# Weaving memory keys and values, queries, cross attention and projection into one order of units, and issuing self-attention scores and values in pairs of slots

### What is the reference?

```python
D_MODEL = 1024; SEQ = 2048; DEC_SEQ = 64; N_MEM = 256; N_MEM_HEADS = 4; MEM_HEAD_DIM = 256

def diff_attend(q, k, v, qpos, kpos, lam, mask):      # 4 heads, two maps of 64 each
    kk = k.reshape(k.shape[:3] + (2, HEAD_DIM))
    s = jnp.einsum('bqhme,bkhme->bhmqk', q, kk) * (HEAD_DIM ** -0.5)
    dist = jnp.abs(qpos[:, None] - kpos[None, :])
    s = s - alibi_slopes()[None, :, None, None, None] * dist
    if mask is not None:
        s = jnp.where(mask, s, -jnp.inf)
    p = jax.nn.softmax(s, axis=-1)
    w = p[:, :, 0] - lam * p[:, :, 1]
    return jnp.einsum('bhqk,bkhv->bqhv', w, v)

def mem_kv(mem, g_mem, w_ck, w_cv):
    m = rmsnorm(mem, g_mem)
    mk = (m @ w_ck).reshape(bsz, N_MEM, N_MEM_HEADS, MEM_HEAD_DIM)
    mv = (m @ w_cv).reshape(bsz, N_MEM, N_MEM_HEADS, MEM_HEAD_DIM)
    return mk, mv                                     # both are outputs too

def cross_attend(h, g_cross, w_cq, w_co, mk, mv):
    q = (rmsnorm(h, g_cross) @ w_cq).reshape(bsz, L, N_MEM_HEADS, MEM_HEAD_DIM)
    s = jnp.einsum('bqhd,bkhd->bhqk', q, mk) * (MEM_HEAD_DIM ** -0.5)
    p = jax.nn.softmax(s, axis=-1)
    o = jnp.einsum('bhqk,bkhd->bqhd', p, mv).reshape(bsz, L, D_MODEL)
    return o @ w_co

hp = hp + merge_groups(yp_ssm, yp_att, w_out)         # projection 2
mkp, mvp = mem_kv(mem_prompt, g_mem, w_ck, w_cv)
hp = hp + cross_attend(hp, g_cross, w_cq, w_co, mkp, mvp)   # projection 3
xp = ffn_half(hp, g_ffn2, w_ffn2_gu, w_ffn2_d)
```

### What was edited?

1. Self-attention: TensorE issues the scores of two slots and then the values that belonged to both steps.
2. The second buffer of `nt` moves off the staging tile of the S5 states, and VectorE's wait for their store, ahead of the first two groups, goes with it.
3. The feature-major product for the prompt's memory keys is dropped; the token-major result is cast and transposed on TensorE (48 transposes in all for three memories; 32 before).
4. Memory, queries, cross attention and projection 3 follow one plan of units, the same for TensorE, ScalarE and VectorE: memory tiles stand among the query tiles, an iteration of cross attention (one head, both halves) has two query or projection tiles around it, in its last eight iterations (64 columns wide) one.
5. The FFN's norms for two blocks take their squares in tiles of their own during the projection; the second reciprocal root has its own tile (`rsf`). Weights of projection 3 load earlier, the cached keys into the place of the query weights.

```diff
--- before.py
+++ after.py
...
-        self.nt = [at("nt%d" % i, o, 768) for i, o in enumerate((25280, 43488))]
-        self.od = [at("od%d" % i, o, 384) for i, o in enumerate((26048, 29768, 44736))]
+        self.nt = [at("nt%d" % i, o, 768) for i, o in enumerate((25280, 44736))]
+        self.od = [at("od%d" % i, o, 384) for i, o in enumerate((26048, 29768, 43488))]
...
-        self.mkT = [at("mkT%d" % i, 17856 + 1024 * i, 2048, BF16) for i in range(3)]
-        self.mvt = [at("mvt%d" % i, o, 2048, BF16) for i, o in enumerate((20928, 35008, 36032))]
-        self.ckraw = [at("ckraw%d" % i, 37056 + 1024 * i, 2048, BF16) for i in range(2)]
-        self.cwo = [at("cwo%d" % i, 39232 + 2048 * i, 4096, BF16) for i in range(2)]
-        self.cp = [at("cp%d" % i, o, 512, BF16) for i, o in enumerate((45504, 45760, 50368))]
-        self.cR = [at("cR%d" % i, 43328 + 512 * i, 512) for i in range(2)]
+        self.mkT = [at("mkT%d" % i, o, 2048, BF16) for i, o in enumerate((52032, 35008, 36032))]
+        self.mvt = [at("mvt%d" % i, o, 2048, BF16) for i, o in enumerate((41408, 37056, 38080))]
+        self.kraw = at("kraw", 45504, 1024, BF16)
+        self.ckraw = [at("ckraw%d" % i, 17856 + 1024 * i, 2048, BF16) for i in range(2)]
+        self.cwo = [at("cwo%d" % i, o, 4096, BF16) for i, o in enumerate((39360, 42432))]
+        self.cp = [at("cp%d" % i, o, 512, BF16) for i, o in enumerate((45504, 45760, 39104, 50368))]
+        self.cR = [at("cR%d" % i, 44480 + 512 * i, 512) for i in range(2)]
...
-        self.pe_proj(e, 2)
-        self.pe_queries(e)
-        self.pe_mem(e)
+        self.pe_proj(e)
...
-    OWN = {("f", 1, 0), ("f", 1, 1), ("m", 1024), ("m", 1536), ("m", 2048), ("c", 1536)}
+    OWN = {("f", 1, 0), ("f", 1, 1), ("m", 1024), ("m", 1536), ("m", 2048), ("c", 1536), ("f", 2, 0), ("f", 2, 1)}
...
         if f == 2:
-            G["c_pv"].wait_ge(e, 47)
+            G["c_pv"].wait_ge(e, 23)
...
-        if f == 2:
-            for (b, c0, c1) in self.ffn_blocks(0):
-                G["p_res"].wait_ge(e, (3, 7, b))
-                self.act_norm(e, ("f", f, b), lambda kc: self.h(kc, c0, c1), c1 - c0)
...
-        for n in range(N + self.STEPS):
+
+        def turn(n):
             use = seven.get(n)
-            if use and use[0] == "keys":
-                self.pe_keys(e, use[1], use[2], before)
-            if n < N:
-                self.pe_scores(e, n, order[n])
-            for k in values.get(n, []):
-                self.pe_values(e, k, order)
             if use and use[0] == "fold":
                 self.pe_sample_fold(e, use[1], before)
             if use and use[0] == "turn" and use[1:] != self.LAST:
                 self.pe_attn_turn(e, use[1], use[2], before)
-            if n == glu:
-                self.pe_s5_glu(e)
+
+        for n0 in range(0, N + self.STEPS, 2):
+            for n in (n0, n0 + 1):
+                use = seven.get(n)
+                if use and use[0] == "keys":
+                    self.pe_keys(e, use[1], use[2], before)
+                if n < N:
+                    self.pe_scores(e, n, order[n])
+                if n == n0:
+                    turn(n)
+            for n in (n0, n0 + 1):
+                for k in values.get(n, []):
+                    self.pe_values(e, k, order)
+                if n == glu:
+                    self.pe_s5_glu(e)
+            turn(n0 + 1)
...
         if k >= 2:
             G["a_ssq"].wait_ge(e, ("p", k - 2))
-        else:
-            G["d_sout"].wait_ge(e, 5)
...
+    MEM = [6, 7, 4, 5, 0, 2, 1, 3]
+
+    def mem_last(self, slot):
+        return self.MEM[6 + slot]
...
+        wv = self.W["w_co"].rearrange("(k p) n -> p k n", p=128)
+        for half in range(2):
+            G["c_tmm"].wait_ge(e, 3 if half else 5)
+            if half:
+                for s in range(2):
+                    g = G["d_mv%d" % (s + 1)]
+                    e.dma_start(out=self.mvt[1 + s][:, :].rearrange("p (t c) -> p t c", c=1024), in_=self.cmv[s].rearrange("(t p) c -> p t c", p=128)
+                                ).then_inc(g.sem, g.up(0))
+            g = G["d_cw%d" % half]
+            e.dma_start(out=self.cwo[half][:, :].rearrange("p (k n) -> p k n", n=512),
+                        in_=wv[:, :, half * 512:(half + 1) * 512]).then_inc(g.sem, g.up(("p", 3)))
+        G["q_mm"].wait_ge(e, (7, 3))
...
-    def pe_mem(self, e):
-        G = self.G
-        for i in range(2):
-            G["c_mput_act"].wait_ge(e, i)
-            G["c_mput_dve"].wait_ge(e, i)
+    def pe_mem_tile(self, e, n):
+        G = self.G
+        i, c, tt = self.MEM.index(n), n // 2, n % 2
+        tv = self.mem_w(c)[:, :].rearrange("p (k n) -> p k n", n=512)
+        G["d_mw%d" % c].wait_ge(e, c)
         G["n_xn"].wait_ge(e, ("mem", 0))
-        k = 0
-        for c in range(4):
-            wi, half = c // 2, c % 2
-            tv = self.mem_w(c)[:, :].rearrange("p (k n) -> p k n", n=512)
-            G["d_mw%d" % (c % 2)].wait_ge(e, c)
-            if wi == 0:
-                for o in range(4):
-                    if k:
-                        G["c_kput"].wait_ge(e, k - 1)
-                    for kc in range(KC):
-                        m = e.matmul(self.ps[2 + c % 2][:, 0:256], lhsT=tv[:, kc, o * 128:(o + 1) * 128],
-                                     rhs=self.mn[:, kc * 256:(kc + 1) * 256], start=kc == 0, stop=kc == KC - 1)
-                    m.then_inc(G["c_kmm"].sem, G["c_kmm"].up(k))
-                    k += 1
-            for tt in range(2):
-                n = 2 * c + tt
-                if self.mem_before(n) is not None:
-                    G["c_tput"].wait_ge(e, self.mem_before(n))
-                for kc in range(KC):
-                    m = e.matmul(self.ps[4 + self.mem_slot(n)][:, :], lhsT=self.mn[:, kc * 256 + tt * 128:kc * 256 + (tt + 1) * 128],
-                                 rhs=tv[:, kc, :], start=kc == 0, stop=kc == KC - 1)
-                m.then_inc(G["c_tmm"].sem, G["c_tmm"].up(n))
-
-    def pe_mem_cached(self, e, s):
-
-        G = self.G
-        G["d_ckraw"].wait_ge(e, 1)
-        for tt in range(2):
-            G["c_ex"].wait_ge(e, 22 + 2 * s + tt)
-            ptv = self.ps[tt][:, :].bitcast(BF16)
-            for kc in range(KC):
-                t = e.transpose(ptv[:, kc * 128:(kc + 1) * 128], self.ckraw[s][:, tt * 1024 + kc * 128:tt * 1024 + (kc + 1) * 128], self.idb[:, :])
-            t.then_inc(G["c_ktr"].sem, G["c_ktr"].up((s, tt)))
+        if i >= 2:
+            G["c_tput"].wait_ge(e, self.MEM[i - 2])
+        for kc in range(KC):
+            m = e.matmul(self.ps[2 + i % 2][:, :], lhsT=self.mn[:, kc * 256 + tt * 128:kc * 256 + (tt + 1) * 128],
+                         rhs=tv[:, kc, :], start=kc == 0, stop=kc == KC - 1)
+        m.then_inc(G["c_tmm"].sem, G["c_tmm"].up(n))
...
+    def act_mem_tile(self, e, n):
+        G = self.G
+        i = self.MEM.index(n)
+        G["c_tmm"].wait_ge(e, n)
+        if i >= 2:
+            G["d_mo%d" % (i % 2)].wait_ge(e, self.MEM[i - 2])
+            G["c_mcast"].wait_ge(e, self.MEM[i - 2])
+        e.activation(out=self.mstg[i % 2][:, :], in_=self.ps[2 + i % 2][:, :], func=AF.Copy
+                     ).then_inc(G["c_tput"].sem, G["c_tput"].up(n))
...
+    def pe_mem_keys(self, e, i):
+
+        G = self.G
+        ms, tt = i // 2, i % 2
+        if ms:
+            G["d_ckraw"].wait_ge(e, 1)
+        else:
+            G["c_mcast"].wait_ge(e, 2 + tt)
+        if i:
+            G["c_kput"].wait_ge(e, i - 1)
+        else:
+            G["n_ln"].wait_ge(e, ("c", 1536))
+        src, o = (self.ckraw[ms - 1], tt * 1024) if ms else (self.kraw, 0)
+        ptv = self.ps[7][:, :].bitcast(BF16)
+        for kc in range(KC):
+            t = e.transpose(ptv[:, kc * 128:(kc + 1) * 128], src[:, o + kc * 128:o + (kc + 1) * 128], self.idb[:, :])
+        t.then_inc(G["c_ktr"].sem, G["c_ktr"].up(i))
...
+    def cross_plan(self):
+
+
+        plan = [("query", n) for n in range(8)]
+        for i in range(8):
+            plan.append(("query", 8 + i))
+            if i % 2:
+                plan.append(("mem", self.MEM[i // 2]))
+        plan.append(("norm", 0))
+        behind = {0: ("mem", 0), 1: ("mem", 2), 3: ("keys", 0), 4: ("mem", 1), 5: ("mem", 3), 7: ("keys", 1)}
+        for i in range(8):
+            plan.append(("query", 16 + i))
+            if i in behind:
+                plan.append(behind[i])
+        for it in range(16):
+            kind, n = ("query", 24 + 2 * it) if it < 8 else ("proj", 2 * it - 16)
+            plan += [("scores", it), (kind, n)]
+            if it:
+                plan.append(("values", it - 1))
+            if it in (12, 13):
+                plan.append(("keys", 2 * it - 22))
+            plan.append((kind, n + 1))
+            if it in (12, 13):
+                plan.append(("keys", 2 * it - 21))
+        for it in range(16, 24):
+            plan += [("scores", it), ("proj", it), ("values", it - 1)]
+        plan.append(("values", 23))
```

(159 more changed lines are left out.)

342 lines of the change are left out of this document (107 added, 235 removed).

### What did one profiled run look like?

How to read it: one execution, slowest core, us unless ns; L and a number is a source line. 1 busy time by engine, 2 the same in 40 slices (tenths; PEclk the granted TensorE clock), 3 DMA queues, 4 the chain that set the end, 5 groups by cost and what they waited for, 6 DMA issues and landing times.

```text
span 1937.0 us, 31845 instructions; the slowest of 8 cores (1916.2 to 1937.0 us)
## 1 busy us (share of the span) xinstructions
PE 1778.7 (92%) x11676; PEld 910.6 (47%) x11676; DVE 749.8 (39%) x1658; ACT 639.1 (33%) x1165; POOL 207.6 (11%) x291
## 2 busy tenths in 40 slices
PE   6899999999999898798888889877999999999997
PEld 3354444554354463365655534423344444555555
DVE  3222132342328978343676353133522222222233
ACT  4222211211222232487878433153211121111222
POOL 1112000110018012010110000000011200011000
PEclk9999999999999988599998999988999999999999
DMA  7677805553028433764875322153048870355222
GB/s 167 100 116 99 113 1 125 71 67 45 0 29 214 57 102 107 140 85 83 137 115 121 67 44 44 30 101 44 1 55 98 104 103 1 44 66 66 44 87 88
DMA packets 189283, 153.98 MB, mean 79 GB/s; under 512 B 15762, under 2 KB 173580, under 8 KB 188092
## 3 DMA queue, kind: packets, MB, share of 16 engines
q0 software_dynamic: 152896, 91.93, 36.1%
q1 hardware_dynamic: 36236, 60.01, 10.3%
HBM read 209.57 MB, written 33.51 MB: 125 GB/s over the span
## 4 chain that ended last, share of the span: by engine, by line
PE 75%; ACT 7%; DVE 6%; issue 4%; DMA 3%; POOL 2%; SPq 1%; ACTq 0%; DVEq 0%; POOLq 0%
PE pp L742 17%; PE pp L713 16%; PE pp L706 16%; PE pp L1914 6%; PE pp L2356 3%; PE pp L2827 3%; PE pp L2295 2%; ACT sq L572 2%; ACT P L2426 2%; PE pp L884 2%; PE pp L600 2%; POOL s5et L1357 1%; DVE s5yt L1798 1%; POOL s5E L1357 1%; PE pp L1017 1%
## 5 line engine op out<-in xcount | busy, mean ns | idle before, releaser
L706 PE MATMUL pp<-xn,wg 128*128 128x512 bf16 (+1 forms) x1760 | 363.8, 348 | 6.2 <-DVE xn L608 3.8
L713 PE MATMUL pp<-xn,wu 128*128 128x512 bf16 (+1 forms) x1760 | 361.7, 348 | 2.8 <-DMA wu<-w_ffn_gu 2.8
L742 PE MATMUL pp<-h,wd 128*128 128x512 bf16 (+1 forms) x1760 | 334.9, 352 | 5.8 <-DVE h L811 3.8
L811 DVE TENSOR_TENSOR h<-pp,sg 128x512 bf16<-128x512 f32 (+1 forms) x220 | 134.7, 612 | 487.2 <-PE pp L713 458.8
L767 ACT ACTIVATE sg<-pp 128x512 bf16<-128x512 f32 (+1 forms) x220 | 117.2, 533 | 492.4 <-PE pp L706 488.6
L706 PEld LDWEIGHTS pp<-xn,wg 128*128 128x128 bf16 x1760 | 159.3, 98 | 174.3 <-issue 13.4
L742 PEld LDWEIGHTS pp<-h,wd 128*128 128x128 bf16 x1760 | 158.9, 99 | 174.6 <-issue 17.0
L713 PEld LDWEIGHTS pp<-xn,wu 128*128 128x128 bf16 x1760 | 159.7, 98 | 170.5 <-issue 6.1
L2426 ACT ACTIVATE P<-pp,kb 128x768 bf16<-128x768 f32 (+2 forms) x204 | 162.1, 828 | 42.0 <-PE pp L2295 19.4
L830 DVE SCALAR_TENSOR_TENSOR hT<-pp,hT 128x512 f32<-128x512 f32 (+1 forms) x80 | 48.5, 610 | 241.3 <-PE pp L742 241.3
L665 POOL DMA_DIRECT2D wg<-w_ffn_gu x44 | 39.1, 888 | 871.0 <-PE pp L713 786.1
(11 more groups left out here) (333 smaller groups left out, 1847.0 us busy)
## 6 DMA issues: line engine op xcount, KB each, us to landing
wg<-w_ffn_gu POOLq DMA_DIRECT2D x44, 512.0 KB, 6.5
wu<-w_ffn_gu POOLq DMA_DIRECT2D x44, 512.0 KB, 8.5
hT<-hsc SPq DMA_DIRECT2D x8, 1088.0 KB, 7.4
xstg<-xp SPq DMA_DIRECT2D x16, 512.0 KB, 6.2
ktok<-ck POOLq DMA_DIRECT2D x16, 512.0 KB, 7.5
vtc<-cv POOLq DMA_DIRECT2D x16, 512.0 KB, 6.0
yp<-yst SPq DMA_DIRECT2D x16, 512.0 KB, 2.6
wd<-w_ffn_d POOLq DMA_DIRECT2D x22, 256.0 KB, 10.9
```

The lines of the kernel that those rows point to most:

```text
L706: m = e.matmul(pg[:, 0:w], lhsT=gv[:, kc, j * 128:(j + 1) * 128], rhs=self.fm(self.xn, kc, c0 - s0, c1 - s0, nc_), start=kc == 0, stop=kc ...
L713: m = e.matmul(pu[:, 0:w], lhsT=uv[:, kc, j * 128:(j + 1) * 128], rhs=self.fm(self.xn, kc, c0 - s0, c1 - s0, nc_), start=kc == 0, stop=kc ...
L742: m = e.matmul(pt[:, 0:w], lhsT=wv[:, hc, o * 128:(o + 1) * 128], rhs=self.fm(self.h1, hc, c0 - s0, c1 - s0, nc_), start=hc == 0, stop=hc ...
L811: e.tensor_tensor(out=self.fm(self.h1, hc, c0 - s0, c1 - s0, s1 - s0), in0=self.ps[2 * r + 1][:, 0:w], in1=self.sg[r][:, 0:w], op=ALU.mult ...
```

### How long did it take before?

| | |
|---|---|
| time, median of 3 runs | 1946.01 us (1942.92 to 2184.41) |
| profiled execution, its own time | 1938.58 us |
| its span, slowest core (3) | 1937.0 us; all cores 1916.2 to 1937.0 us |
| mean granted TensorE clock, core 3 | 0.960 |
| TensorE matmul busy | 1778.7 us, 92% |
| VectorE busy | 749.8 us, 39% |
| ScalarE busy | 639.1 us, 33% |
| GpSimd busy | 207.6 us, 11% |
| chain that ended last, by engine | TensorE 75%, ScalarE 7%, VectorE 6%, issue 4%, DMA 3% |

### What was expected?

TensorE was taken to bound the kernel where the change acts. The terms 40 + 10 + 6 = 56 us came off 1946 us, giving 1890 us, range 1866 to 1914 us.

### What happened to the run time?

New time over old: 0.9748, so faster.

The changed kernel takes 1893.11 us (median of 5 runs, 1892.75 to 1896.46), a ratio of 0.9748 to the kernel before, 95% interval 0.973 to 0.9767: 2.5% faster, some 49 us. Some launches of every one of these kernels ran with the cores of one or both dies at a lower granted clock and took 2.5 to 14% longer (the 2184.41 us of the kernel before is one), and times, medians and ratios from here on leave them out.

A forecast was written before the change was run, and what follows sets the result against it.

The forecast's parts named there:

- 40 us from the stretch of memory, cross attention and projection 3: Memory, cross attention and projection 3: 176 us become 120 us of TensorE work plus 16 us kept, saving 40 us.
- 10 us from a dropped wait in self-attention: Self-attention at 817 us: the wait for the S5 states' store held VectorE 10.35 us, and TensorE; 10 us counted.
- 6 us from pairs of slots: Self-attention: pairing halves some 200 changes of 0.17 us, 17 us on TensorE; 6 us counted, ScalarE's exponentials being nearly as dense.
- 16 us for waits and clock: Same stretch: kept for stores beside weight loads, values divided before projection tile 24, narrow iterations and a clock not always full.
- duplicate key product: Memory keys: the 64 key matmuls, 8.3 us, go; TensorE also waited 4.1 us between key tiles.
- The rival that one fixed order would let a late store stop queries and scores together: ScalarE and TensorE share one order; losing the weave's 40 us and 10 more, with no gain from pairs, gives 1946 us.
- its sentence on the other side: Strongest way to the other side: late stores or evictions give 1946 us; if pairs also starved ScalarE, about 1990 us.
- The unit of the sum: Wide matmuls on TensorE: 0.22 us each, as 25 took 5.56 us; about 496 of them make 110 us.

### Why the predicted time was right, and where one of its steps failed

The prediction gave 1890 us with a range of 1866 to 1914; the kernel took 1893.11. It added three terms: 40 us from the stretch of memory, cross attention and projection 3, 10 us from a dropped wait in self-attention, and 6 us from pairs of slots. The first two hold; the third has the wrong sign. On a median core the three measured 41.3, about 9 and -7.3 us, together 43 us, and the median span fell by 42.6 us, not by 56. That the time still came within 3 us of the forecast is in part luck. The forecast started from 1946.01 us, the highest of three times of the kernel before (the others were 1938.49 and 1942.92 us); its later launches had a median of 1939 us, from where the same 56 us would have given 1883 us. And the time, that of the slowest core, fell by 46 us from there, 49 us by the ratio, where the median span fell by 42.6 us.

**The main cause is the stretch from the first query tile to the second FFN.** It went from 234.2 to 192.9 us (medians of eight cores): 41.3 of the 42.6 us by which the median span fell. On core 3 it went from 238.4 to 192.2 us: TensorE's idle time fell by 26.0 us (37.4 to 11.4 us), since memory tiles, query tiles and projection tiles stand where it had waited for evictions and exponentials, and its busy time by 20.2 us, of which 7.1 us are the dropped key product (8.3 us) less the 16 transposes in its place (1.2 us), and the other 13.1 us go with the higher clock (mean 0.99 in place of 0.94). The prediction counted the matmuls left from the memory tiles on at 120 us and kept 16 us for waits and clock; queries apart (62.4 us), 130.5 us were measured, so 10.5 us were kept. The kernel with parts of the weave taken back gave:

| configuration | the stretch, us | step |
|---|---|---|
| kernel before | 234.2 | |
| nothing woven: own tiles for the norms' squares, both halves' scores ahead of the values, new order and loads of the memory tiles | 220.1 | -14.1 |
| second key product dropped | 217.2 | -2.9 |
| memory tiles among the query tiles | 203.7 | -13.5 |
| cross attention among query and projection tiles | 192.9 | -10.8 |

The steps hold for this order only, as each moves waits that the next one removes. What the first step holds was not separated; it can be read by place: 5.0 us in projection 3 with its norms (71.0 to 66.0 us), 4.9 us between the queries and the first scores (34.5 to 29.6 us), 3.3 us in the iterations (66.0 to 62.7 us). With the norms' squares back in two shared tiles, and all else woven, the stretch took 200.0 us in place of 192.9. The last step contains waits that the changed kernel's single bank for transposing the cached keys brings in, so not all of it is a fault of the old order.

**Dropping the duplicate key product brought less than counted where nothing was woven.** The prediction read it at 8.3 us of matmuls and 4.1 us of waits between its tiles. Dropping it with nothing woven brought 2.9 us, since the transposes that replace it wait 6.3 us for a cast there, and the iterations behind it took 3.1 us longer (65.8 us for 62.7). In the woven kernel the same 16 transposes wait for nothing and cost 1.2 us of matmul time; what the product would cost among other tiles was not tried.

**Waits and clock were counted rightly as what the new order removes.** Before the change memory, cross attention and projection 3 ran at 0.94, 0.89 and 0.94 of the full clock and TensorE waited 8.16 us for the eviction of a memory tile; after it the woven stretch ran at 1.00 but for its last 46 us, at 0.96. The rival that one fixed order would let a late store stop queries and scores together did not come: with the memory tiles two query tiles apart TensorE waits for none of them (no idle time ahead of the 64 memory matmuls), while with the eight tiles in one block the evictions waited 3.07 and 2.23 us for stores and TensorE 4.63 us for the cast behind them.

**The dropped wait is worth what its row said.** The prediction took 10 us for the 10.35 us that VectorE waited, ahead of its first division in self-attention, for the S5 states' store. With the wait put back alone the kernel took 1902.3 us in place of 1893.11 (ratio 0.9808 for 0.9748), self-attention up to the GLU took 81.1 us in place of 71.2, and all of it 289.8 in place of 281.2. Before the change TensorE stood still for 9.06 us with VectorE there, as its first values of the second group needed the bank that VectorE had to read.

**The pairs of slots failed, and in sign.** The step said: 0.17 us at each change from scores to values, half of some 200 changes, 17 us on TensorE, of which 6 us would count since ScalarE is nearly as dense. With self-attention issued slot by slot again, self-attention took 273.9 us, with pairs 281.2 us: 7.3 us lost on a median core. A saving at the changes was there: behind the GLU the weight loads ahead of the values stood idle for 13.3 us in place of 21.2 us, and by the starts of the matmuls pairs saved some 8 us there (an estimate, core 3). It was smaller for each change than the step had it, 0.11 us of TensorE, as the 0.17 us are idle time of the weight load alone, and the changes between 64 and 128 rows were not halved (224 to 177). What failed is the price on the other side: ScalarE's exponentials waited 28.4 us for scores in place of 19.4 us, TensorE waited 19.0 us for exponentials in place of 12.3 us, and its idle time in that stretch rose from 23.0 to 32.6 us. That two values in a row delay the next scores is the likely reason. The prediction named that loss only in its sentence on the other side. The slowest core, which is the time, shows it less: 1889.4 us slot by slot, 1893.11 us with pairs, with intervals that cover each other. So 6 us of the sum were not there.

The Trainium skill, page "TensorEngine Tiling (Array Packing)", section "Key Properties", says that a change of the tiling mode drains TensorE. The trace agrees: score matmuls use 64 rows and value matmuls 128, the weight load behind such a change stood idle for 0.17 us, and the value matmul starts 0.11 us later than the columns ahead of it need. By that rule alone pairs would have gained.

The unit of the sum, 0.22 us for a matmul of 512 columns, was read from 25 matmuls in 5.56 us. The Trainium skill, page "TensorE: Matmul & The Clock Gate", section "Back-to-back issue gap", gives N / 2.4 + 2.5 ns at the full clock as the gap of an isolated matmul, 215.8 ns for 512 columns as an estimate, and about 131 ns for a stream of weight loads and matmuls. The trace has such a stream and agrees with the first figure, (5.56 - 0.38) / 24 = 0.216 us, and not with the second.

### What carries over to other kernels?

Where TensorE alternates between stages with short waits, count the matmuls at full clock from a dense row and compare with the length of the stretch: 176 us for 120 us of work was most of the forecast here, and it was that term that held. A fence between two stages is best bridged by independent tiles around the unit that waits for a store, an eviction or a transpose; where a stage's own order already gives ScalarE one unit of lead, as with both halves' scores first, there is little left to fill (TensorE was busy for 29.25 of 30 us there without the weave), and the gain lies where that order is broken. Where two engines are nearly equally dense, a saving on one that makes its work lumpier is to be priced by what the other then waits, and not by a share of the saving. And the median over the cores, stage by stage, shows what the slowest core's time hides.

### What did the runs show of the hardware that was not expected?

Short waits of TensorE cost twice, once as idle time and once as clock, and the second part was the larger one. With cross attention out of the weave, the 17 us that hold waits of 1.00 and 2.00 us at the cached keys had a mean granted clock of 0.70 and the 14 us behind them 0.83, with four score matmuls taking 1.91 us in place of 1.03; the 30 us ahead of them, with TensorE busy for 29.25, ran at 1.00. The same matmuls cost core 3 9.2 us more of busy time over the whole stretch than in the woven kernel, and only 2.9 us more of idle time.

Steps between two engines cost more than the listed waits. With the norms' squares in shared tiles the stretch grew by 7.1 us where TensorE's listed waits for squares sum to 2.8 us. Most of it is pace: eight matmuls took 4.92 and 4.63 us in the two norms in place of 1.89, since two of them began every 1.24 or 1.25 us, as ScalarE took 0.61 to 0.63 us for a square. Behind the first norm the granted clock was 0.50 from 1318 to 1320 us, and value matmuls took 1.06 us a pair in place of 0.59.
